# Four projections computed feature block by feature block, in a two-layer hybrid diffusion block

## The edit

The wait for all eight blocks goes. The four tiles of the first chunk (HQ, HQ+1, ZF, ZF+1) get a loop of their own: the four banks are taken first, then, for each block of hT as it is counted ready, one product goes into each of the four banks. The projections behind them are unchanged.

```diff
-                pe.wait_ge(sem("h_ready"), L * PER_LAYER["h_ready"] + KD)
 
                 def project(item):
...
+                led = CHUNKS[0]
+                n0 = first_unit[("in", L, 0)]
+                in_banks = [begin(L, *item) for item in led]
+                arrived(n0)
+                for k in range(KD):
+                    if k == KD // 2:
+                        arrived(n0 + 1)
+                    pe.wait_ge(sem("h_ready"), L * PER_LAYER["h_ready"] + k + 1)
+                    for ps, item in zip(in_banks, led):
+                        c, c0, w = chunk_of(item)
+                        q_lo = lo if item[1] in QUERY_TILES else 0
+                        ins = mm(ps[:, q_lo:TOK], unit(n0 + k // 4)[:, k % 4, c0:c0 + w], hT[:, k, q_lo:TOK], k == 0, k == KD - 1)
+                        if k == KD - 1:
+                            end(ins, (L, *item))
+
                 for n, item in enumerate(PROJ_FIRST + PROJ_LEAD):
+                    if item in led:
+                        continue
                     project(item)
                     if L and n < 2:
                         modulate_columns(mods_after(("first", "second")[n]))
```

## What the kernel has to compute

```
h  = modulate(rms_norm(x,  norm1_g), sh1,  sc1)     # latent tokens
hc = modulate(rms_norm(xc, norm1_g), sh1c, sc1c)    # context tokens
p  = split_columns(jnp.dot(h,  w_in))               # 15 parts, 3584 columns
pc = split_columns(jnp.dot(hc, w_in))
...                                                 # four mixers, from p and pc
x  = x + g1 * jnp.dot(concatenate(mixers), w_out)   # then the experts
```

## Where the time went without the edit

| | |
|---|---|
| time, median of 3 (lowest to highest) | 2047.26 us (2042.87 to 2049.73) |
| the profiled execution: its own time | 2044.66 us |
| its span | 2042.9 us |
| TensorE matmul, busy | 1650.3 us (81%) |
| VectorE, busy | 535.4 us (26%) |
| ScalarE, busy | 406.7 us (20%) |
| GpSimd, busy | 205.3 us (10%) |
| DMA over the span | 264 GB/s in the mean |

### Its profile

How to read it: one execution, slowest core, us unless ns; L and a number is a source line. 1 busy time by engine, 2 the same in 40 slices (tenths; PEclk the granted TensorE clock), 3 DMA queues, 4 the chain that set the end, 5 groups by cost and what they waited for, 6 DMA issues and landing times. The chain is left out here.

```text
span 2042.9 us, 28066 instructions
## 1 busy us (share of the span) xinstructions
PE 1650.3 (81%) x9586; PEld 894.4 (44%) x9586; DVE 535.4 (26%) x1317; ACT 406.7 (20%) x698; POOL 205.3 (10%) x265
## 2 busy tenths in 40 slices
PE   5999998999878777777776779888859877777784
PEld 3445554444444333333333545554635433333333
DVE  3154732354430000110002133533541001000102
ACT  2231241342411010101012231142321101011011
POOL 2043301000000000000001013200000000000001
PEclk8999997989989999999998788988879999999996
DMA  9823221451679999999998111111159999999993
GB/s 381 288 83 125 100 107 42 168 204 62 252 285 401 411 412 409 411 407 412 406 388 346 64 41 51 74 41 42 63 202 412 412 416 419 417 407 417 418 419 127
DMA packets 86300, 538.40 MB, mean 264 GB/s; under 512 B 12152, under 2 KB 13240, under 8 KB 26208
## 3 DMA queue, kind: packets, MB, share of 16 engines
q1 hardware_dynamic: 69312, 494.44, 59.7%
q0 software_dynamic: 9936, 30.57, 4.5%
q10 hardware_dynamic: 6992, 12.62, 1.6%
HBM read 511.33 MB, written 26.25 MB: 263 GB/s over the span
## 5 line engine op out<-in xcount | busy, mean ns | idle before, releaser
L637 PE MATMUL bank<-ring,featT 128*64 128x256 f32 (+1 forms) x2560 | 371.0, 436 | 99.6 <-DMA ring<-in_w_expert 73.3
L637 PEld LDWEIGHTS bank<-ring,featT 128*64 128x64 f32 x2560 | 176.0, 140 | 283.8 <-DMA ring<-in_w_expert 133.9
L637 PE MATMUL bank<-featT 128*64 128x512 f32 (+5 forms) x1248 | 251.3, 501 | 47.7 <-DVE featT L1987 23.6
L637 PE MATMUL bank<-hT,ring 128*128 128x512 f32 (+1 forms) x672 | 269.5, 560 | 18.6 <-issue 9.7
L1982 DVE TENSOR_TENSOR featT<-featT,bank 128x256 f32<-128x256 f32 x64 | 26.9, 421 | 857.0 <-PE bank L637 857.0
L637 PEld LDWEIGHTS bank<-hT,ring 128*128 128x128 f32 x672 | 133.0, 202 | 143.8 <-issue 127.8
L637 PEld LDWEIGHTS bank<-featT 128*64 128x64 f32 (+2 forms) x1248 | 100.6, 149 | 164.3 <-issue 72.7
L637 PE MATMUL bank<-ring,hT 128*128 128x512 f32 (+1 forms) x256 | 103.0, 556 | 0.0
L637 PE MATMUL bank<-featT,ring 128*128 128x512 f32 (+1 forms) x256 | 91.5, 505 | 4.0 <-ACTq L1168 2.2
L637 PE MATMUL bank<-scratch,featT 128*64 128x256 f32 x512 | 63.5, 391 | 38.7 <-DMA scratch<-in_w_expert 38.7
L1326 POOL TENSOR_TENSOR inv_rms<-mean_sq,minus_half 128x8 f32<-128x8 f32 x22 | 35.9, 1639 | 538.0 <-DVEq L1452 538.0
(11 more groups left out here) (242 smaller groups left out, 1672.4 us busy)
## 6 DMA issues: line engine op xcount, KB each, us to landing
ring<-in_w_expert SPq DMA_DIRECT2D x192, 1024.0 KB, 28.1
featT<-in_w_expert SPq DMA_DIRECT2D x96, 1024.0 KB, 28.6
ring<-in_w_mod SPq DMA_DIRECT2D x48, 1024.0 KB, 8.2
vtok<-in_w_expert SPq DMA_DIRECT2D x32, 1024.0 KB, 27.8
Wst<-in_w_expert SPq DMA_DIRECT2D x32, 1024.0 KB, 28.4
scratch<-in_w_expert SPq DMA_DIRECT2D x32, 1024.0 KB, 28.4
ring<-in_w_in SPq DMA_DIRECT2D x28, 1024.0 KB, 8.2
y_rows<-zeros POOLq DMA_DIRECT2D x1, 12288.0 KB, 48.8
```

What stands on the lines that cost most here:

```text
L637: return pe.matmul(out, lhsT, rhs, start=start, stop=stop, skip_group_check=True, **kw)
```

## Measured

The edit hardly moved the run time (-0.28%).

| | before | after |
|---|---|---|
| median of 18 executions each (lowest to highest) | 2044.62 us (2040.92 to 2049.73) | 2040.45 us (2035.65 to 2045.82) |
| ratio after to before, 95% interval | | 0.9972 (0.9961 to 0.9982) |
| the profiled execution: its own time, its span | 2044.66, 2042.9 us | 2038.97, 2037.2 us |
| TensorE matmul, busy | 1650.3 us (81%) | 1652.9 us (81%) |
| TensorE idle just before the products of hT and ring | 18.6 us | 10.8 us |

The change makes the kernel faster by 0.28%. In microseconds that is 5.7, with an interval from 3.7 to 8.0 (2044.62 x 0.0028, x 0.0018 and x 0.0039). The ratio is not the quotient of the two medians: they differ by 4.2 us, which lies in the interval too.

A forecast was written before the change was run, and what follows sets the result against it. TensorE was taken as the limit, with one hole per layer. Gains of 1.2 (layer 0), 6.7 (layer 1) and about 0.5 us (clock) sum to 8.4, less a little for evacuations: 2039 us, between 2033.5 and 2044.

The forecast's parts named there:

- the band of 0.3%: Whole kernel: time within 0.3% of before, chance 0.28; faster had 0.69, slower 0.03.
- TensorE stands still until all eight blocks are made, and the work is the same: Each layer: TensorE idles 9.74 us (layer 0) and 8.86 us (layer 1) before the same 64 matmuls, reordered.
- Layer 1: the four projections end 6.7 us earlier: Layer 1: TensorE begins at about 1137.5 us, never waits at 2.6 us a block, and ends 6.7 us earlier.
- Layer 0: most is lost to one bank, and 1.2 us remain: Layer 0: the spread norm's bank, freed at 52.63 us, lets TensorE start at about 52.8, not 53.98: 1.2 us.
- About 0.5 us of clock, as TensorE stands still for a shorter time: Layer 1, first projection: some of its extra 2.1 us (5.5 against 3.45) may go after a shorter hole, about 0.5.
- A little lost, as the evacuations come in a bunch: Evacuations of the projections now come in a bunch, taking a little, not sized, off the 8.4 us sum.
- Both gains reach the end: Both layers' gains should reach the end: later mixer work hangs on these products, and expert loads start behind the mixers.
- The fear that TensorE, fed thinly, would stay slow for all of the four projections: Both layers: slow pace for all 64 matmuls each would add some 20 us, about 2,060 us; chance of slower 0.03.

## Review

### Why the prediction was right, and where it was off

The forecast was 2039 us, 8 us under the median known then; measured were 2040.45 us and a gain of 5.7 us (3.7 to 8.0). That the time was hit within 1.5 us is in part luck: the forecast started from a median of three executions, 2047.26 us, where eighteen gave 2044.62, and this offset a gain that was forecast too large. The measured 0.28% also lies just inside the band of 0.3% that had the smaller chance, 0.28 against 0.69 for more; its interval (0.18 to 0.39%) reaches to both sides. The reasons, one by one:

- *TensorE stands still until all eight blocks are made, and the work is the same.* Right, and this is the main cause of the outcome: the idle time of TensorE before these products fell from 18.6 to 10.8 us, by 7.8 us, with the same 672 matmuls. The gain follows this idle time through every variant. With the loop in layer 0 alone it was 17.6 us, and the kernel 0.4 us faster (-2.0 to 2.9); with the loop in layer 1 alone 11.8 us, and 8.4 us faster (5.3 to 11.5); with the loop in both layers and the bank of the spread inverse norm moved out of its way 5.0 us, and 13.1 us faster (8.8 to 17.6); with the wait split for the first projection alone, in its one bank, 6.0 us, and 10.4 us faster (7.0 to 13.9). The idle time that each saves (1.0, 6.8, 13.6 and 12.6 us) lies in its interval.
- *Layer 1: the four projections end 6.7 us earlier.* Right. TensorE started 1.2 us after ScalarE began with the blocks, where it had been 8.0, a gain of 6.8; the fourth projection ended 5.8 us earlier in the changed kernel, and 7.0 and 6.7 us earlier in the two variants with the same code in layer 1 (the loop there alone, and the norm's bank moved).
- *Layer 0: most is lost to one bank, and 1.2 us remain.* The loop takes four banks before its first product, and VectorE reads the spread norm from one of them until its eighth multiplication. Right in its mechanism: with that norm two jobs later, so that it lies in another bank, TensorE started 1.2 us after the first work on the blocks where the changed kernel waits 7.1. The size was 1.0 us (7.1 against 8.1 before); the start was at 53.09 and not at 52.8.
- *About 0.5 us of clock, as TensorE stands still for a shorter time.* This step failed. From TensorE's start to the fourth evacuation in layer 1 it took 22.7 us before and 23.7 in the changed kernel: the slow pace lasted longer, not shorter. With the loop in layer 1 alone it took 22.5, and with the norm's bank moved 22.8. In these runs starting after 2.1 us of idle time gave back nothing on average over starting after 8.9. The traces show why the idle time hardly mattered: the granted clock was at the lower of its two levels (0.50 of full speed, 1.2 GHz) well before it. In the kernel before it was 0.50 from 1120 to 1130 us, while TensorE was busy all the time with the small products of the norm, and still until 1147 us, where the projections had begun at 1144.28. In the changed kernel it was 0.50 from 1122 to 1132 us in the same way, and until 1145 us after a start at 1140.00.
- *A little lost, as the evacuations come in a bunch.* Nothing of it shows: from the fourth evacuation of layer 1 to the first load of expert weights the kernel before took 320.1 us, and the changed kernel, the one with the loop in layer 1 alone and the one with the norm's bank moved took 317.8, 319.9 and 320.2. A loss smaller than this scatter would not be seen.
- *Both gains reach the end.* Right, as far as the intervals of the times go. From the first load of expert weights in layer 1 to the end the kernel before took 555.8 and 556.6 us in two profiles, the changed one 555.8, the one with the loop in layer 1 alone 557.2 and the one with the norm's bank moved 555.6.

So the sum should have been 7.8, the idle time alone, which lies within the measured interval; the 8.4 that was forecast lies just above it. That the spans of the two profiles differ by 5.7 us is the net of several things: in the execution of the changed kernel the mixers of layer 0 took 451.1 us where the profile of before had 445.8, the mixers of layer 1 took 2.4 us less, and the stretch between the layers 1.2 us less. The unchanged kernel, profiled again, took 453.3 us for the same mixers of layer 0, so they are long without the change too; and the loop in layer 0 alone made the kernel at most 2.0 us slower, so these 5.3 us are not the change's doing. Why the granted clock falls in one execution and not in the other is left open.

The fear that TensorE, fed thinly, would stay slow for all of the four projections did not come true: a block cost it 2.6 us (between the weight loads at 1150.58 and 1153.15 us of the changed kernel), and blocks come every 1.0 us, so it never waited once it had begun. The forecast priced this case at some 20 us, from a first projection of 5.5 us against 3.45, which mixes both paces. In the changed kernel a matmul of 512 columns took 0.85 us at the slow pace (weight loads at 1143.55 and 1144.40 us) and 0.43 at the full one (1149.29 and 1149.72). At twice the time, all four projections in both layers would have cost about 43 us more than with their slow start alone (an estimate: 20.6 and 27.4 us at full pace once more, less the 4.9 us that the slow start cost in the kernel before). Even in a variant that splits the wait for the first projection alone, in its one bank, where TensorE does stop for 0.28 us at a block, the next projection ran at full pace (1145.42 to 1148.87, 3.45 us, as before).

The Trainium skill, in "Perfetto Trace Analysis", section "Identifying the Most-Contended Engine", says that the busy share of matmuls is no good measure of how near TensorE is to its limit. In this case the share read 81% before and 81% after, and what moved was the idle time before one group, from 18.6 to 10.8 us; how near TensorE is to its limit no run here measures. Its section "Optimization Strategy" tells the reader to find an engine's gaps and the semaphore behind each. Here the trace of the changed kernel names ScalarE's blocks as the end of the 8.77 us gap in layer 0, and the run with the norm's bank moved, where the gap was 2.91 us, shows that it was the bank.

### What to carry to other kernels

A wait for all of a tile's blocks can be split into one wait per block wherever the consumer accumulates over blocks; where all that follows waits for the consumer, as here, its worth is read from the idle time before the consumer that goes away: 6.8 us in layer 1 (8.9 before, 2.1 after). Before taking several banks at once, look up who held each one last: asking for four cost this kernel 5.9 us in layer 0 (a start 7.1 us after the first work on the blocks, against 1.2), since VectorE reads one of them until its part of the last block. Taking the bank only when its first product is due, with the wait split in the first projection alone, is a smaller edit and gave 10.4 us (7.0 to 13.9); the intervals do not tell it from the loop with the norm's bank moved (8.8 to 17.6).

### What the runs showed of the hardware

The same instructions of the kernel before took 445.8 us in one execution and 453.3 in another, in the mixers of layer 0. The pieces of the difference sit at a few places, some 1.6 us each, and in the windows of the trace the granted clock is lower there. The windows' columns are stretch, its length, busy time of each engine with its count, mean granted clock, DMA share, GB/s. First the kernel with the loop in layer 1 alone, whose layer 0 is that of before:

```profile
85.00:130.00 45.00, 42.69 (x129) 19.35 (x129) 18.97 (x36) 15.91 (x23) 11.68 (x16) 1.00 0.48 180
...
430.00:480.00 50.00, 46.66 (x178) 21.72 (x175) 24.86 (x75) 16.47 (x43) 0.00 (x0) 0.93 0.22 84
```

Then the kernel before, profiled again:

```profile
85.00:130.00 45.00, 42.69 (x123) 20.00 (x122) 18.97 (x36) 15.74 (x22) 11.66 (x16) 0.96 0.48 179
...
430.00:480.00 50.00, 46.71 (x175) 20.10 (x172) 24.32 (x75) 15.94 (x43) 0.00 (x0) 0.85 0.25 99
```

What one such place looks like, in the timelines of TensorE of the same two:

```profile
113.41 1.16 PE L637 MATMUL bank<-scratch 64*128 64x128 f32 x16 [2.31 <-DVEq L1728]
114.50 7.13 PE L637 MATMUL bank<-ring,hT 128*128 128x512 f32 x16
```

```profile
113.75 2.08 PE L637 MATMUL bank<-scratch 64*128 64x128 f32 x16 [2.31 <-DVEq L1709]
115.76 7.81 PE L637 MATMUL bank<-ring,hT 128*128 128x512 f32 x16
```

In both, TensorE had waited 2.31 us for VectorE just before. In one it went on at full pace; in the other the same 16 small products took 2.08 us and not 1.16, and the next 16 took 7.81 and not 7.13, together 1.6 us. The granted clock was 1.00 up to 113 us in both; then it was 1.00 from 113.40 to 121.50 us in the first, and 0.50, the lower level of 1.2 GHz, from 113.75 to 115.76 us in the second. The 26 executions of the kernel before lie between 2042.40 and 2052.84 us, and the two profiles of it differ by 7.6 us in this one stretch. So a single profile can't show a gain of a few microseconds by its span; the stretch that was changed can.
